# Norm sums in two pairs of PSUM banks, earlier first copies of the up projection, and moved table parts and stores in a two-layer decoder kernel

**Profiler page.** One profiled execution on the slowest core, in us unless ns is written; L12 is line 12 of the kernel. 1 busy time (PEld: TensorE's weight loads), 2 busy tenths in 40 slices (PEclk: granted clock), 3 DMA queues, 4 the chain that ended last, 5 costly groups with the idle time before them and its releaser, 6 DMA issues.

```text
span 2748.8 us, 40312 instructions; the slowest of 8 cores (2735.1 to 2748.8 us)
## 1 busy us (share of the span) xinstructions
PE 2123.4 (77%) x11824; PEld 1091.2 (40%) x11824; DVE 1924.5 (70%) x3666; ACT 1390.9 (51%) x2516; POOL 211.6 (8%) x405
## 2 busy tenths in 40 slices
PE   4665585678978989788886657787896999798885
PEld 2332242234533434444443323343453444354453
DVE  7888776655558974888645877576546895588854
ACT  2333242354368754877554342245436875387743
POOL 1210000000001100010002101000000110011000
PEclk9776697889989999899998767899998999899997
DMA  9343452733329630433227244382421952153212
GB/s 175 56 78 69 73 119 44 163 130 81 72 56 186 107 66 30 105 51 51 66 60 222 45 115 69 80 213 78 108 53 55 194 92 54 39 108 51 39 35 92
DMA packets 149445, 246.17 MB, mean 90 GB/s; under 512 B 28912, under 2 KB 94192, under 8 KB 146416
## 3 DMA queue, kind: packets, MB, share of 16 engines
q0 software_dynamic: 61648, 114.06, 27.1%
q1 hardware_dynamic: 87584, 129.55, 14.5%
HBM read 294.89 MB, written 62.71 MB: 130 GB/s over the span
## 4 chain that ended last, share of the span: by engine, by line
DVE 38%; PE 31%; issue 13%; ACT 10%; DMA 6%; DVEq 1%; ACTq 0%; SPq 0%; POOL 0%; POOLq 0%
DVE arena L323 19%; DVE arena L316 15%; PE psa L1934 8%; PE psa L931 7%; ACT arena L332 6%; PE psa L1928 4%; PE psa L963 3%; PE psa L937 3%; ACT arena L335 3%; DVE arena L1413 2%; DMA ud<-arena 1%; DMA arena<-res 1%; DVE arena L326 1%; PE psa L1816 1%; DMA arena<-xT 1%
## 5 line engine op out<-in xcount | busy, mean ns | idle before, releaser
L332 ACT ACTIVATE arena<-arena 128x384 f32<-128x384 f32 (+7 forms) x1186 | 775.8, 689 | 334.3 <-DVE arena L316 122.4
L323 DVE SCALAR_TENSOR_TENSOR arena<-arena 128x512 f32<-128x512 f32 (+9 forms) x1162 | 756.7, 701 | 116.9 <-ACT arena L332 47.0
L316 DVE TENSOR_TENSOR arena<-arena 128x512 f32<-128x512 f32 (+16 forms) x1274 | 669.0, 543 | 197.2 <-ACT arena L1828 104.6
L1928 PE MATMUL psa<-arena 128*128 128x384 bf16 (+1 forms) x3520 | 690.2, 358 | 108.0 <-ACT arena L335 105.7
L323 DVE SCALAR_TENSOR_TENSOR arena<-arena,psa 128x384 f32<-128x384 f32 (+1 forms) x400 | 241.4, 605 | 409.3 <-ACT arena L332 143.9
L1928 PEld LDWEIGHTS psa<-arena 128*128 128x128 bf16 x3520 | 347.5, 100 | 450.5 <-issue 174.8
L931 PE MATMUL psa<-arena 128*128 128x384 bf16 (+1 forms) x1920 | 414.7, 361 | 67.8 <-ACT arena L332 63.7
L335 ACT COPY arena<-psa 128x512 f32<-128x512 f32 (+5 forms) x664 | 271.8, 469 | 349.7 <-DVE arena L326 135.7
L332 ACT ACTIVATE arena<-psa,arena 128x384 f32<-128x384 f32 (+5 forms) x344 | 197.4, 597 | 357.6 <-PE psa L931 232.9
L1934 PE MATMUL psa<-arena 128*128 128x384 bf16 (+1 forms) x1760 | 349.3, 357 | 4.4 <-ACT arena L335 4.4
L931 PEld LDWEIGHTS psa<-arena 128*128 128x128 bf16 x1920 | 190.7, 101 | 251.0 <-issue 105.3
(11 more groups left out here) (68 smaller groups left out, 1019.4 us busy)
## 6 DMA issues: line engine op xcount, KB each, us to landing
arena<-w_up POOLq DMA_DIRECT2D x176, 256.0 KB, 3.9
arena<-w_gate POOLq DMA_DIRECT2D x32, 768.0 KB, 8.1
res<-arena SPq DMA_DIRECT2D x9, 1536.0 KB, 7.3
arena<-res SPq DMA_DIRECT2D x9, 1536.0 KB, 7.8
res<-arena SPq DMA_DIRECT2D x6, 2048.0 KB, 7.9
arena<-res SPq DMA_DIRECT2D x6, 2048.0 KB, 14.4
arena<-w_br POOLq DMA_DIRECT2D x32, 320.0 KB, 9.5
arena<-w_dn POOLq DMA_DIRECT2D x8, 1024.0 KB, 12.4
```

What stands on the lines that cost most here:

```text
L316: return dve.tensor_tensor(out, a, b, op).then_inc(DVE, n('dve_done', *point))
L323: return dve.scalar_tensor_tensor(out, a, s, b, op0, op1).then_inc(DVE, n('dve_done', *point))
L332: return act.activation(out, a, func, **kw).then_inc(ACT, n('act_done', *point))
L1928: x = pe.matmul(ps[:, 0:w], wup[sl_][:, k, :], xb[:, k, c0:c0 + w], start=k == 0, stop=k == KC - 1)
```

**Timings so far.**

- time, median of 3 runs: 2751.8 us
- the profiled execution, its own time: 2749.86 us
- span of its slowest core (core 1): 2748.8 us
- spans of the eight cores: 2735.1 to 2748.8 us
- busy: PE / DVE / ACT / POOL: 77% / 70% / 51% / 8%
- chain that ended last: DVE / PE / issue / ACT / DMA: 38% / 31% / 13% / 10% / 6%
- mean granted TensorE clock of the core: 0.891

**Reference program.**

```python
def trunk_layer(x, st_re, st_im, st_pool, st_conv, start_pos, p):      # 2 layers
    mix, h_re, h_im, v_rows, pool_buf = token_mix(x, st_re, st_im, st_pool, start_pos, p)
    x1 = layer_norm(ALPHA * x + mix, p['ln1_g'], p['ln1_b'])
    ff, conv_buf = conv_ffn(x1, st_conv, p['ffn_w_up'], p['ffn_conv_w'], p['ffn_conv_b'], p['ffn_w_down'])
    x2 = layer_norm(ALPHA * x1 + ff, p['ln2_g'], p['ln2_b'])

def conv_ffn(x, past, w_up, conv_w, conv_b, w_down):                    # D 1024, D_FF 2816
    h = x @ w_up
    hc = jnp.concatenate([past, h], axis=1)
    y = conv_b + sum(hc[:, k:k + t] * conv_w[k] for k in range(3))
    val, gate = y[..., :D_FF], y[..., D_FF:]
    return (jax.nn.gelu(gate) * val) @ w_down, hc[:, -2:]
```

**Change tried.** The sums of successive norm tiles alternate between banks 5, 6 and banks 4, 7; the products of w_o and of the down projection go round in banks 0 to 3 only, and the down projection starts four partial chunks ahead of the last pairs, not six. The first pair's copies of each up-projection half (`evac`) are placed between the outputs of the norm that precedes them (`evac_head`). In the merge, the matmuls and copies of the state-space units come one step later, the GLU parts too, and the parts of layer 1's tables are dealt to other steps, the first of them on ACT split in two. At the seam of the layers the writes of `ud` stand ahead of the reload of the tables, and the last store is done in two halves. The programs of each engine are emitted engine by engine over both layers, in the same order.

```diff
-        zf_at, zf_by = (11, 2) if l == 0 else (29, 3)
+        zf_at, zf_by = (12, 2) if l == 0 else (30, 3)
...
-        def par_act():
+        def par_act1():
             table(AF.Exp)
             act.wait_ge(S[f'd_par{l}'], 16)
             sact(dt_, sl[:, SP_LS:SP_LS + 16], AF.Exp, 'dt', l)
+
+        def par_act2():
+            table(AF.Exp)
             act.wait_ge(DVE, at('dve_done', 'x1', l))
...
# PE, between merge steps
-                VU(unit_step(s, 6, 6))
+                VU(unit_step(s, 7, 6))
...
-                if nxt and s == 37:
+                if nxt and s == 36:
                     nxt.mat_pe(1)
...
# ACT, between merge steps
-                YE(unit_step(s, 6, 6))
+                YE(unit_step(s, 7, 6))
...
                     if s == 23:
-                        nxt.par_act()
-                    if s in (32, 37):
-                        nxt.mat_act((s - 32) // 5)
-                    if s in (32, 38, 41, 44):
-                        nxt.turn_act((s - 32) // 3 - (s > 32))
+                        nxt.par_act1()
+                    if s == 25:
+                        nxt.par_act2()
+                    if s in (32, 36):
+                        nxt.mat_act((s - 32) // 4)
+                    if s == 34:
+                        nxt.turn_act(0)
+                    if s in (39, 42, 45):
+                        nxt.turn_act((s - 36) // 3)
...
# DVE, between merge steps: par_dve1..4 from steps 23, 24, 26, 27 to 24, 26, 27, 29;
# mat_dve1, mat_dve2 from 29, 30, 33, 35 to 30, 31, 34, 36; turn_dve(0) from 32 to 33;
# turn_dve2 from 36, 39, 42, 45 to 37, 40, 43, 46
...
# w_o and down projection
-                b, ps = ring6(('prod', key, i, dc))
+                b, ps = ring(('prod', key, i, dc))
...
-                for dc in range(6):
-                    b, ps = ring6(('prod', dkey, first, dc))
+                for dc in range(4):
+                    b, ps = ring(('prod', dkey, first, dc))
                     terms(ps, dkey, first, dc, 0, 18, 0, w)
...
-                    if q < 6:
+                    if q < 4:
...
# sums of a norm
         if dc == 0:
-            take(5)
-            take(6)
...
+            sumbanks[key, i] = ((5, 6), (4, 7))[len(sumbanks) % 2]
+        b1, b2 = sumbanks[key, i]
+        if dc == 0:
+            take(b1)
+            take(b2)
...
# ACT, first norm's last tile
             for dc in range(KC):
                 ln_out(key, 4, dc, SP_LN1G, SP_LN1B, sl, True)
+                evac_head(0, dc - 1)
...
+        def evac_head(hf, p):
+
+            if not 0 <= p < len(pieces(hf)):
+                return
+            if p == 0 and hf == 0:
+                act.wait_ge(S['d_xo0'], at('d_xo0', okey, last_of(0)))
+            elif p == 0:
+                act.wait_ge(S['d_xo0'], at('d_xo0', dkey, 0))
+            evac(hf, 0, *pieces(hf)[p])
...
-                for j, ti in pieces:
-                    evac(0, j, ti)
...
# ACT, last norm tile of a down-projection half
                     ln_out(dkey, tis[-1], dc, SP_LN2G, SP_LN2B, sl, not last)
+                    if hf == 0:
+                        evac_head(1, dc - 1)
...
# SP, seam of the layers
+            udw(0)
+            udw(1)
             if l:
                 sp.dma_start(out=tab_all[:, 0:6144], in_=tabd[:, 0:6144]).then_inc(S['d_tin'], n16('d_tin', l))
-            udw(0)
-            udw(1)
...
# SP, end
-            ln_store(dkey, 4, dst)
+            if last:
+                c0, w = TILES[4]
+                for a in (0, 4):
+                    sp.wait_ge(ACT, at('act_done', 'ln', dkey, 4, a + 3))
+                    sp.dma_start(out=dst[:, a:a + 4, c0:c0 + w], in_=xt[1][:, a:a + 4, 0:w]).then_inc(S['d_xo1'], n16('d_xo1', dkey, 4))
+            else:
+                ln_store(dkey, 4, dst)
```

More of the change, by code:

```diff
@@ L649, in build_tables @@
             pass
-        B.sp, B.pool, B.par_act, B.par_dve = b_sp, b_pool, par_act, par_dve
+        B.sp, B.pool, B.par_act1, B.par_act2, B.par_dve = b_sp, b_pool, par_act1, par_act2, par_dve
         B.par_dve1, B.par_dve2, B.par_dve3, B.par_dve4 = par_dve1, par_dve2, par_dve3, par_dve4
@@ L1042, in act_U, with prog_act @@
                 'uf', l, cc, ti)
-        def prog_act():
+        def prog_act(evac_head):
             def U(hf, cc):
@@ L1161, in between @@
                     if s == 23:
-                        nxt.par_act()
-                    if s in (32, 37):
-                        nxt.mat_act((s - 32) // 5)
-                    if s in (32, 38, 41, 44):
-                        nxt.turn_act((s - 32) // 3 - (s > 32))
+                        nxt.par_act1()
[7 more added lines that the diff above has]
+                        nxt.turn_act((s - 36) // 3)
             if l == 0:
-                own.par_act()
+                own.par_act1()
+                own.par_act2()
                 own.turn_act(0)
@@ L1505, in between @@
                 if nxt:
-                    if s == 23:
+                    if s == 24:
                         nxt.par_dve1()
-                    if s == 24:
+                    if s == 26:
                         nxt.par_dve2()
-                    if s == 26:
+                    if s == 27:
                         nxt.par_dve3()
-                    if s == 27:
+                    if s == 29:
                         nxt.par_dve4()
-                    if s == 29:
+                    if s == 30:
                         nxt.mat_dve1(0)
-                    if s == 30:
+                    if s == 31:
                         nxt.mat_dve2(0)
-                    if s == 32:
+                    if s == 33:
                         nxt.turn_dve(0)
-                    if s == 33:
+                    if s == 34:
                         nxt.mat_dve1(1)
-                    if s == 35:
+                    if s == 36:
                         nxt.mat_dve2(1)
-                    if s in (36, 39, 42, 45):
-                        nxt.turn_dve2((s - 36) // 3)
+                    if s in (37, 40, 43, 46):
+                        nxt.turn_dve2((s - 37) // 3)
                     if s in (38, 41, 44):
@@ L1760, in prog_sp @@
             ln_store(key, 4, mid)
[L1762 to L1768, removed]
+        slots[key] = [0, 1, 2, 0, 1] if nxt else [2, 1, 0, 2, 1]
         class Front:
             pass
-        Front.pe_head, Front.act_U, Front.uorder, Front.sp_head, Front.body = pe_head, act_U, uorder, sp_head, body
+        Front.pe_head, Front.act_U, Front.uorder, Front.sp_head = pe_head, act_U, uorder, sp_head
+        Front.pool, Front.pe, Front.act, Front.dve, Front.sp = prog_pool, prog_pe, prog_act, prog_dve, prog_sp
         return Front
@@ L1804, in ln_cast @@
         sact(sqs[q % 3][:, 0:w], x, AF.Square, 'cast', key, i, dc)
-    sumseq = []
+    sumseq, sumbanks = [], {}
     def ln_sums_pe(key, i, dc):
@@ L1813, in ln_sums_pe @@
         if dc == 0:
-            take(5)
-            take(6)
-        pe.matmul(bank(5)[:, 0:w], ones_bf, xbs[q % 3][:, 0:w], start=dc == 0, stop=dc == KC - 1)
-        pe.matmul(bank(6)[:, 0:w], ones_bf, sqs[q % 3][:, 0:w], start=dc == 0, stop=dc == KC - 1).then_inc(
+            sumbanks[key, i] = ((5, 6), (4, 7))[len(sumbanks) % 2]
[3 more added lines that the diff above has]
+            take(b2)
+        pe.matmul(bank(b1)[:, 0:w], ones_bf, xbs[q % 3][:, 0:w], start=dc == 0, stop=dc == KC - 1)
+        pe.matmul(bank(b2)[:, 0:w], ones_bf, sqs[q % 3][:, 0:w], start=dc == 0, stop=dc == KC - 1).then_inc(
             PE, n('pe_done', 'sums', key, i, dc))
         if dc == KC - 1:
-            users[5] = [('act_done', 'mean', key, i)]
-            users[6] = [('dve_done', 'var0', key, i)]
+            users[b1] = [('act_done', 'mean', key, i)]
+            users[b2] = [('dve_done', 'var0', key, i)]
     def ln_mean(key, i):
@@ L1827, in ln_mean @@
             act.wait_ge(DVE, at('dve_done', 'nrm', key, i - 1, KC - 1))
-        act.mul(mean[:, 0:w], bank(5)[:, 0:w], 1.0 / D).then_inc(ACT, n('act_done', 'mean', key, i))
+        act.mul(mean[:, 0:w], bank(sumbanks[key, i][0])[:, 0:w], 1.0 / D).then_inc(ACT, n('act_done', 'mean', key, i))
         table(AF.Sqrt)
@@ L1838, in ln_var @@
         after()
-        vstt(rstd[:, 0:w], bank(6)[:, 0:w], 1.0 / D, rstd[:, 0:w], ALU.mult, ALU.subtract, 'var0', key, i)
+        vstt(rstd[:, 0:w], bank(sumbanks[key, i][1])[:, 0:w], 1.0 / D, rstd[:, 0:w], ALU.mult, ALU.subtract, 'var0', key, i)
         after()
@@ L1862, in ln_out, with ffn @@
         sact(x, x, AF.Identity, 'ln', key, i, dc, bias=b, scale=g)
-    def ffn(l, mid, dst, after_):
+    def ffn(l, mid, dst):
         sl = spm[l]
@@ L1913, in prog_pool, with prog_pe @@
                 pool.dma_start(out=wg_sb, in_=w_g[l + 1]).then_inc(S['d_wg'], n16('d_wg', l + 1))
-        def prog_pe():
+        def prog_pe(after_):
             def up(hf, pi):
@@ L1956, in down @@
                             pe.wait_ge(DVE, at('dve_done', 'g', key, NPAIR - 1, i))
```

(55 more changed lines are left out.)

**Forecast.** The change was taken to act at handovers between PE, DVE and ACT, with PE the chain behind the down projection's wait; 27 us lost less 34 gained gave -7, so 2744 us, between 2724 and 2768.

**After the run.** About level: a run takes 0.36% less time than it did.

The changed kernel takes 2744.89 us against 2756.28 us (medians of all 16 executions of each); the ratio of the compared runs is 0.9964, 95% interval 0.9952 to 0.9977, so it is faster by 0.36%, 9.9 us. The time is that of the slowest core; the mean of the eight cores' spans scatters less. Over the 12 executions kept it is 2735.2 us for the change (standard error 0.6). The kernel before, timed again beside the experiments, has 2739.6 (23 executions, 0.8) and 2740.2 (11, 1.0), so this mean moves little from one session to the next.

The account below looks back on a forecast made before the run.

Parts of the forecast that it names:

- 27 us loss: Down projections of both layers: two partial chunks fall behind the wait in each half, 7.8 and 5.9 us, about 27 us.
- 34 us of gains: Up-projection starts 13 us, first ud write about 8, table part and moved steps 11, halved last store 2.
- The second pair saves nothing: Norm sums: the next tile's casts stand behind the mean and variance that free the first pair anyway; no saving.
- 3 us per start, four starts: Up-projection starts: interleaved copies feed PE early and bring DVE's taps sooner, an estimated 3 us each, 13 us in all.
- its way to the other side: Up-projection starts held by DVE and ACT, moved steps bringing little: kernel slower, about 2766 us; chance of slower 0.25.
- its 11 us: Merge, both layers: splitting the table part hides some of the cpd load; with steps moved by one, 11 us.
- a row for the load of the tables' inputs: Profile row cited for the merge: the cpd load, 12.34 us, a few of which splitting the table part hides.
- 7.3 us for 8: Layer seam: first ud chunk's write, 17.93 us beside the table load against 9.08 later, gives back about 8 us.
- 2.2 us for 2: End of the kernel: the halved last store gives 2 us.

**Why the prediction came out right.**

The forecast was 2744 us as the sum of a 27 us loss and 34 us of gains, and 2744.9 was measured. The measured outcome is the difference of two large parts. The four product banks lost 26 us, and with six product banks and one pair of sum banks put back the mean of the cores' spans fell from 2735.2 to 2710.2 us. Against that stand 33 us of gains: 16 in the merges from the moved steps, 7.6 from the earlier first copies, 7.3 at the seam of the layers and 2.2 at the last store. The mechanism of the loss was right. Two of the gains were mis-sized, in opposite directions.

**The loss was sized right.** The prediction said that with four banks two partial chunks of 18 terms fall behind a wait that does not move, 7.8 us in each first half and 5.9 in each second. From the last product of the gate to the first reciprocal of the second norm, the starts of the four down projections grew by 6.2 and 8.5 us in the first halves and by 5.6 and 5.8 in the second, and with the banks put back they shrank to within 0.7 us of before. One detail was wrong: in layer 0, in both halves, most of the wait stands ahead of the partial chunks (7.48 us on core 1 in the first half, until ACT's copies have read the up projection's last products out of the banks), not behind them. In layer 1's first half it stands behind, as forecast, as 3.94 and 7.62 us, and the 12 matmuls between took 4.17 us, at a granted clock of 0.61, where 22 take 4.91 at full clock; there the loss was the largest. The Trainium skill, Perfetto Trace Analysis, section Matmul Optimizations, advises: "Ensure all 8 PSUM banks are being leveraged". Both kernels use all eight; the traces add that two banks given from the products to the sums cost 26 us.

**The second pair saves nothing, as forecast.** The step was that the next tile's casts stand behind the mean and variance that free the first pair. PE idles 4.51 us at a tile boundary on core 1 with one pair and with two, and with the second pair alone taken away the mean of the cores' spans stayed at 2735.2 us (standard error 1.2).

**The copies were mis-sized, 7.6 us and not 13.** The step that failed is "3 us per start, four starts" (12, written as 13). Three of the four starts gained 0.3 us or less: in layer 0's first half DVE idles 4.84 us ahead of the first taps, against 4.85 before, because ACT writes the norm outputs and the copies in either order, and its work sets the start. Only layer 1's second start gained, 2.3 us: ACT has half as many outputs to write there and idles 0.78 us between them, and the copies fill these pauses. The rest is PE's head start, worth 2.3 and 1.8 us just behind the first taps of the second halves: ACT waited 1.0 and 0.5 us for PE's next products there (core 1) and no longer does. Putting the copies back cost 6.7 us in the trace (ratio 1.0003 to the kernel before, where the change has 0.9964). The prediction had named this as its way to the other side, that DVE and ACT and not the copies hold the starts; it came true at three of the four.

**The moved steps were mis-sized the other way, 16 us and not 11.** With all steps of the merge put back the kernel took 2762.7 us, 18 more and slower than before. Behind its 11 us the prediction had a row for the load of the tables' inputs, but none for the one-step move. In layer 1 it is that move, of the matmuls of the state-space units: PE waited 21.8 us for DVE ahead of them and now, one merge step later, waits 4.5. In layer 0 it is the tables' new steps, most of it the split of their first part on ACT: PE's wait behind the load of the tables' inputs falls from 14.0 to 7.2 us (means of eight cores), because two more merge steps now go ahead of it, while the load itself lands no earlier. The later units gain nothing there: with them put back alone, layer 0's merge was 0.8 us shorter on four cores, within their scatter, and layer 1's 7.4 us longer.

**The seam came out as forecast, 7.3 us for 8, but not for the reason alone.** The forecast was that the first write of `ud`, issued ahead of the table reload, lands some 8 us sooner. On core 1 it took 10.54 us in place of 17.93. With the old order put back only 3.7 us returned: DVE's wait for that write grew by 6.9 us, but its next wait, for a later reload of the tables, shrank by 2.8. The other half is open. The Trainium skill, DMA: Bandwidth & Descriptors, section Queues, rings and completion order, says that each DMA engine takes descriptors of one ring in ring order; the writes, issued first, landed sooner, which agrees.

**The halved last store gave 2.2 us for 2.** No run put it back alone; the figure is the stretch from the last reciprocal to the end, 17.2 us before and 15.0 after. That the sum came out so near is luck: two errors of some 5 us with opposite signs, in the copies and the steps, cancel.

**What to carry to other kernels.**

PSUM banks that let PE work ahead of a fixed wait are worth the matmuls that fit in them; before giving them away, check in program order that a second buffer removes a wait at all. When an operation waits on another engine, put a piece of independent work of the same engine ahead of it (one step was enough here), and split a part that waits for a load from a part that does not. Moving work within an engine that is itself the last to end gains nothing, however long another engine's idle time looks, unless that engine has pauses which the moved work can fill.

When the slowest of eight cores is what is timed, read small changes from the mean of the cores' spans over many executions as well: here its standard errors were 0.6 to 1.5 us, where the ratio's intervals reached 3 to 11 us to either side.

**What the runs showed of the hardware.**

The granted clock after a short idle time was not the same in like places. At one boundary between two norm tiles TensorE idled 4.51 us in both kernels (core 1). In the kernel before, the first matmul of 512 columns after it took 0.58 us, and the granted clock over 4 us from there was 0.60, near the 1.2 GHz level. In the changed kernel the first two took 0.38 us each and the clock fell only behind them: it was 0.63 over 4 us, and the 22 matmuls after these two took 6.60 us, against 5.87 before. So when a short idle time is paid for could not be read from its length alone. The spans of one execution's eight cores lay 23 us apart (2720.8 to 2744.0), more than the effect that was measured.
